# Expert weight loads and waits in quarters for every pair, last down products by rows, final norm row loaded early

## The diff under test

Every gate, up and down matrix of every pair is loaded in four quarters of 512 KB, the two experts of a pair in turn, with one semaphore for each quarter (shared by the two experts). TensorE waits for each quarter before the products that read it. In the loop the slots are refilled after the same events as before. The last pair's down products go by weight rows (f outermost, both column halves n inside); the other pairs keep their order. The final norm's row is loaded after pair 1's gate quarters. Some semaphores are merged into others; these parts of the diff are left out.

```diff
-        down_in = [[sem(f"down{e}_lo_in"), sem(f"down{e}_hi_in")] for e in range(2)]
+        up_in = [sem(f"up_quarter{q}_in") for q in range(4)]
+        down_in = [sem(f"down_quarter{f}_in") for f in range(FK)]
         slot_in = w_in_sem + [sem("w_ready4")]
         n_loads = [slot_of.count(s) for s in range(6)]
+        gate_in, gate_in0 = [slot_in[0], slot_in[1], slot_in[RING], wab_in], [16 * n_loads[0], 16 * n_loads[1], 16 * n_loads[RING], 32]
+        hidden_in = [(gate_in, gate_in0), (up_in, [0] * 4)]
...
-            def expert_load(e, s, half=None):
+            def expert_load(e, s, q):
 
                 src = (w_gate, w_gate, w_up, w_up, w_down, w_down)[s]
                 e = e + s % 2
                 src = src[e, :, :] if isinstance(e, int) else src[bass.ds(e, 1), :, :].rearrange("a d f -> (a d) f")
                 src = src.rearrange("(p k) n -> p k n", p=P)
                 if s < 4:
-                    sp.dma_start(slots[s], src).then_inc(slot_in[s], 16)
-                for n in range(2 if s >= 4 else 0):
-                    if n == half or half is None:
-                        sp.dma_start(down[s][:, 2 * n:2 * n + 2, :], src[:, 2 * n:2 * n + 2, :]).then_inc(down_in[s - 4][n], 16)
+                    sp.dma_start(slots[s][:, 2 * q:2 * q + 2, :], src[:, 2 * q:2 * q + 2, :]).then_inc(hidden_in[s // 2][0][q], 16)
+                else:
+                    sp.dma_start(down[s][:, q, :], src[:, q, :]).then_inc(down_in[q], 16)
 
             for s in range(RING + 1):
                 if s in (0, 2):
                     sp.wait_ge(out_mm, 4 + 2 * s)
-                expert_load(0, s)
+                for q in range(4):
+                    expert_load(0, s, q)
             sp.wait_ge(stat_ready, 2 + KD)
             sp.wait_ge(x_ready, 2)
-            expert_load(0, 5)
+            for q in range(4):
+                expert_load(0, 5, q)
             def pair_loads(i):
-                for s in range(4):
-                    if isinstance(i, int) and (s < 2 or i == 1):
+                for n in range(2):
+                    if isinstance(i, int) and (n == 0 or i == 1):
                         continue
-                    sp.wait_ge((gate_mm, up_mm)[s // 2], i)
-                    expert_load(2 * i, s)
-                for n in range(2):
-                    sp.wait_ge(down_mm, 3 * i - 2 + 2 * n)
+                    sp.wait_ge((gate_mm, up_mm)[n], i)
+                    for q in range(4):
+                        for s in (2 * n, 2 * n + 1):
+                            expert_load(2 * i, s, q)
+                for q in range(4):
+                    if q in (0, 2):
+                        sp.wait_ge(down_mm, 3 * i - 2 + q)
                     for s in (4, 5):
-                        expert_load(2 * i, s, n)
-
-            def quarters(i, n, src, seen, done):
+                        expert_load(2 * i, s, q)
+
+            def quarters(i, n, seen, done):
                 for q in range(4):
                     if q < 3:
                         sp.wait_ge(gate_part, seen + q)
                     else:
                         sp.wait_ge(done, i)
-                    for e in range(2):
-                        s = 2 * n + e
-                        sp.dma_start(slots[s][:, 2 * q:2 * q + 2, :], src[2 * i + e, :, :].rearrange("(p k) n -> p k n", p=P)[:, 2 * q:2 * q + 2, :]).then_inc(slot_in[s], 16)
-
-            quarters(1, 0, w_gate, 1, gate_mm)
-            quarters(1, 1, w_up, 4, up_mm)
+                    for s in (2 * n, 2 * n + 1):
+                        expert_load(2 * i, s, q)
+
+            quarters(1, 0, 1, gate_mm)
+            sp.wait_ge(x1t_mm, TT)
+            sp.dma_start(final_row, final_rows).then_inc(pc_in, 16)
+            quarters(1, 1, 4, up_mm)
             pair_loads(1)
-            quarters(2, 0, w_gate, 7, gate_mm)
+            quarters(2, 0, 7, gate_mm)
             pair_loads(2)
             with sp.Fori(EARLY + 1, NPAIR) as i:
                 pair_loads(i)
 
-            sp.wait_ge(x1t_mm, TT)
-            sp.dma_start(final_row, final_rows).then_inc(pc_in, 16)
...
             def hidden_products(i, n):
-                more = 48 * min(i, EARLY - n) if isinstance(i, int) else 48 * (EARLY - n)
-                for e in range(2):
-                    pe.wait_ge(slot_in[2 * n + e], i * 16 + 16 * (n_loads[2 * n + e] + 1) + more)
                 for k in range(KD):
+                    if k % 2 == 0:
+                        pe.wait_ge(hidden_in[n][0][k // 2], i * 32 + 32 + hidden_in[n][1][k // 2])
                     if k in (2, 4, 6) and isinstance(i, int) and i < EARLY - n:
                         last.then_inc(gate_part, 1)
                     for e in range(2):
...
             def down_products(i):
                 pe.wait_ge(at_ready, i + 1)
-                for half in range(2):
+                steps = [(f, n) for f in range(FK) for n in range(2)] if isinstance(i, int) and i == NPAIR - 1 else \
+                    [(2 * half + f, n) for half in range(2) for n in range(2) for f in range(2)]
+                for x, (f, n) in enumerate(steps):
+                    if f not in [g for g, _ in steps[:x]]:
+                        pe.wait_ge(down_in[f], i * 32 + 32)
                     for e in range(2):
-                        pe.wait_ge(down_in[e][half], i * 16 + 16)
-                    for n in range(2):
-                        for f in (2 * half, 2 * half + 1):
-                            for e in range(2):
-                                last = nc.tensor.matmul(ps[64 * e:64 * e + 64, 5 + n, :], e_act_t[:, f, 64 * e:64 * e + 64],
-                                                        down[4 + e][:, f, n * 512:(n + 1) * 512], start=(f == 0), stop=(f == FK - 1),
-                                                        tile_position=(0, 64 * e))
-                        if half or n:
-                            last.then_inc(down_mm, 1)
+                        last = nc.tensor.matmul(ps[64 * e:64 * e + 64, 5 + n, :], e_act_t[:, f, 64 * e:64 * e + 64],
+                                                down[4 + e][:, f, n * 512:(n + 1) * 512], start=(f == 0), stop=(f == FK - 1),
+                                                tile_position=(0, 64 * e))
+                    if x == 3 or f == FK - 1:
+                        last.then_inc(down_mm, 1)
```

More of the change, by code:

```diff
@@ L190, in hybrid_step @@
         wab_in = sem("wab_in")
-        h0_in = sem("h0_in")
-        s0_in = sem("s0_in")
+        states_in = sem("states_in")
         w_in_sem = [sem(f"w_ready{i}") for i in range(RING)]
@@ L195, in hybrid_step @@
         act_step = sem("act_step")
-        silu_zero = sem("silu_zero")
         silu_ready = sem("silu_ready")
@@ L384, in hybrid_step @@
         rest_dve = sem("rest_dve")
-        router_in = sem("router_in")
         rows_selected = sem("rows_selected")
@@ L400, in hybrid_step @@
         gexp_ready = sem("gexp_ready")
-        rank_mm = sem("rank_mm")
         sel_ready = sem("sel_ready")
@@ L404, in hybrid_step @@
         slots_ready = sem("slots_ready")
-        rows_mm = sem("rows_mm")
-        rows_ready = sem("rows_ready")
         cur_ready = sem("cur_ready")
@@ L588, in _ @@
             for d in range(2):
-                pool.dma_start(h_st[:, 2 * d, :], h0_ssd[d]).then_inc(h0_in, 16)
+                pool.dma_start(h_st[:, 2 * d, :], h0_ssd[d]).then_inc(states_in, 16)
             for j in range(NJ):
@@ L605, in _ @@
             pool.wait_ge(ssd_m_ready, len(SSD_UNITS))
-            pool.dma_start(router_sb, router).then_inc(router_in, 16)
+            pool.dma_start(router_sb, router).then_inc(states_in, 16)
             def inverse_step(j, n):
@@ L622, in _ @@
             for d in range(2):
-                pool.dma_start(dn_s[:, 1, d, :], s0_dn[d, :, :, :].rearrange("k h v -> k (h v)")).then_inc(s0_in, 16)
+                pool.dma_start(dn_s[:, 1, d, :], s0_dn[d, :, :, :].rearrange("k h v -> k (h v)")).then_inc(states_in, 16)
             for j in range(NJ):
@@ L694, in _ @@
             last.then_inc(stat_ready, 1)
-            pe.wait_ge(silu_ready, 1)
+            pe.wait_ge(silu_ready, 2)
             ada_products(0, 0, range(KD))
@@ L948, in state_reads @@
                         if j == 1:
-                            pe.wait_ge(s0_in, 32)
+                            pe.wait_ge(states_in, 80)
                     for h in range(4):
@@ L1120, in _ @@
                                  start=(u == 0), stop=(u == TT - 1), skip_group_check=True)
-            nc.tensor.matmul(ranks(1, TT), mask("strict_up"), any_e[:, 1:TT, :], start=False, stop=True, skip_group_check=True).then_inc(rank_mm, 1)
+            nc.tensor.matmul(ranks(1, TT), mask("strict_up"), any_e[:, 1:TT, :], start=False, stop=True, skip_group_check=True).then_inc(info_mm, 1)
             turn_h2(1)
@@ L1153, in gate_rows @@
                                                    mod[:, 5 * KD + k, i:i + 1].to_broadcast([P, P]), mask("ident"))
```

(24 more changed lines are left out.)

## What the kernel has to compute

```python
def hier_moe(h, lp):                    # t: 384 tokens x 1024; comb: weights of the chosen experts
    ...
    for grp in range(N_EXPERT_GROUPS):
        sl = slice(grp * EXPERTS_PER_GROUP, (grp + 1) * EXPERTS_PER_GROUP)
        a = jnp.einsum('td,edf->tef', t, lp['w_gate'][sl])
        u = jnp.einsum('td,edf->tef', t, lp['w_up'][sl])
        act = jax.nn.silu(a) * u * comb[:, sl, None]
        out = out + jnp.einsum('tef,efd->td', act, lp['w_down'][sl])
    ...
# x = x + gt2 * hier_moe(h);  y = rmsnorm(x, final_norm_w)
```

## Baseline

| | |
|---|---|
| median of 3 runs | 1172.71 us |
| the profiled execution: its time, its span | 1171.63 us, 1169.7 us |
| granted TensorE clock, mean | 0.961 |
| PE busy | 1037.3 us, 89% |
| DVE, ACT, POOL busy | 44%, 25%, 20% |
| HBM read, mean rate over the span | 278.12 MB, 242 GB/s |

### One profiled run, no edit

The page is one execution under the profiler, slowest core; times in us unless marked ns, Lnnn a source line. Parts: engine busy times, 40 slices in busy tenths (PEclk is TensorE's granted clock), DMA queues, the critical chain, the costliest instruction groups (busy, mean ns, idle before and its releaser), DMA issues.

```text
span 1169.7 us, 21559 instructions
## 1 busy us (share of the span) xinstructions
PE 1037.3 (89%) x9055; PEld 679.7 (58%) x9055; DVE 514.2 (44%) x1013; ACT 293.9 (25%) x663; POOL 228.9 (20%) x180
## 2 busy tenths in 40 slices
PE   2799999998898788888999799998988989999895
PEld 1599999997554577778555454443433433444342
DVE  0675776213874455667410433442332333333344
ACT  2432333434452334344100330110111111111112
POOL 0554555561141322322000200000000000000000
PEclk9899999999996999999999899999998999999998
DMA  9742423416052600100412589999999999999993
GB/s 358 255 144 73 144 97 120 144 73 243 10 207 87 253 4 4 40 3 22 144 46 99 214 307 387 407 425 427 425 426 426 424 426 426 426 425 425 426 426 126
DMA packets 54909, 279.11 MB, mean 239 GB/s; under 512 B 6712, under 2 KB 14136, under 8 KB 36016
## 3 DMA queue, kind: packets, MB, share of 16 engines
q1 hardware_dynamic: 51296, 270.12, 57.4%
q0 software_dynamic: 3536, 7.85, 1.8%
HBM read 278.12 MB, written 4.72 MB: 242 GB/s over the span
## 4 chain that ended last, share of the span: by engine, by line
PE 60%; DMA 23%; DVE 10%; ACT 3%; issue 2%; POOL 1%; SPq 1%; DVEq 0%; ACTq 0%
DMA ring_b<-in_w_up 18%; PE ps L734 18%; PE ps L1173 13%; PE ps L1003 7%; DMA ring_a<-in_w_gate 4%; PE ps L1191 2%; PE ps L675 2%; DVE temp L1793 1%; PE ps L824 1%; DMA kv<-in_pos_t 1%; PE ps L926 1%; PE ps L952 1%; PE ps L979 1%; PE ps L804 1%; PE ps L833 1%
## 5 line engine op out<-in xcount | busy, mean ns | idle before, releaser
L734 PE MATMUL ps<-h_hi,w_split 128*128 128x392 f32 x784 | 204.3, 342 | 0.6 <-POOL w_split L584 0.6
L1173 PE MATMUL ps<-ring_b,temp 128*64 128x512 f32 x512 | 124.3, 642 | 28.9 <-DMA ring_b<-in_w_up 28.9
L734 PEld LDWEIGHTS ps<-h_hi,w_split 128*128 128x128 f32 x784 | 143.6, 188 | 3.5 <-issue 2.5
L734 PE MATMUL ps<-h_lo,w_split 128*128 128x392 f32 x392 | 134.2, 342 | 0.0
L584 POOL TENSOR_TENSOR w_split<-ring_a,w_split 128x1024 fp32r<-128x1024 f32 x46 | 114.5, 2489 | 92.3 <-ACT w_split L1309 92.3
L1173 PE MATMUL ps<-ring_a,temp 128*64 128x512 f32 x512 | 114.6, 599 | 7.8 <-DMA ring_a<-in_w_gate 6.9
L1191 PE MATMUL ps<-mix,temp 128*64 128x512 f32 x256 | 112.9, 594 | 2.5 <-issue 0.7
L1191 PE MATMUL ps<-kv,temp 128*64 128x512 f32 x256 | 113.3, 596 | 0.0
L2020 DVE SCALAR_TENSOR_TENSOR temp<-temp,silu_c,ps 128x512 f32<-128x512 f32 x16 | 12.0, 747 | 227.5 <-PE ps L1173 227.5
L1173 PEld LDWEIGHTS ps<-ring_b,temp 128*64 128x64 f32 x512 | 43.7, 147 | 107.9 <-issue 107.9
L1173 PEld LDWEIGHTS ps<-ring_a,temp 128*64 128x64 f32 x512 | 42.6, 139 | 76.7 <-issue 76.5
(11 more groups left out here) (329 smaller groups left out, 1652.3 us busy)
## 6 DMA issues: line engine op xcount, KB each, us to landing
ring_b<-in_w_up SPq DMA_DIRECT2D x30, 2048.0 KB, 18.1
ring_a<-in_w_gate SPq DMA_DIRECT2D x28, 2048.0 KB, 17.3
mix<-in_w_down SPq DMA_DIRECT2D x32, 1024.0 KB, 16.4
kv<-in_w_down SPq DMA_DIRECT2D x32, 1024.0 KB, 18.5
ring_a<-in_w_in SPq DMA_DIRECT2D x11, 2048.0 KB, 7.7
ring_a<-in_w_ada SPq DMA_DIRECT2D x6, 2048.0 KB, 11.4
ring_b<-in_w_ada SPq DMA_DIRECT2D x6, 2048.0 KB, 19.1
ring_a<-in_w_gate SPq DMA_DIRECT2D x16, 512.0 KB, 6.9
```

The source lines that it names most:

```text
L734: last = nc.tensor.matmul(ps[:, 2 + n % 3, 0:ROW], w[:, k, :], h[:, k, :], start=(k == 0 and x == 0), stop=(k == KD - 1 and x == 2))
L1173: last = nc.tensor.matmul(ps[64 * e:64 * e + 64, 2 + n, :], xg_t[:, k, 64 * e:64 * e + 64], slots[2 * n + e][:, k, :], start=(k == 0), sto ...
```

## Expected

The prediction took the kernel as bound by its transfers from about 735 us to the end of the weight loads. It summed 1172.7 + 13.5 (quarters) - 6 (tail) = 1180 us, range 1167 to 1188.

## Measured

The edit cost 1.0% of the run time.

| | before | after |
|---|---|---|
| median | 1171.26 us (4 runs, 1168.2 to 1173.03) | 1185.92 us (4 runs, 1182.66 to 1186.41) |
| the profiled execution: its time, its span | 1171.63, 1169.7 us | 1186.41, 1184.4 us |
| packets on the hardware queue over the span | 51296 | 85568 |

The changed kernel is slower: the ratio is 1.0101 with a 95% interval of 1.0075 to 1.0127, that is 9 to 15 us; the medians are 14.7 us apart.

What follows compares the result with a forecast made beforehand.

Steps and rivals of the forecast that it cites:

- Bound by transfers: From about 735 us to the end of the weight loads, transfers set the time: 426 GB/s, all DMA engines busy.
- The price of quarters: Expert weight stream, 735 to 1148 us: 413 GB/s instead of 426 in 512 KB quarters, 13 to 14 us more.
- The tail: Last pair: TensorE follows the stream closely, 1.8 us of down products remain behind the last landing; 6 us gained.
- The first pairs: Start of the stream: no loss in the sum beyond the norm row's zero, at most 1.2 us more.
- The norm row: Final norm row's 0.5 MB load, moved to the first pairs with slack soon after: zero, at most 1.2 us more.
- the merged semaphores: Semaphores merged into others: counted as nothing.
- the strongest rival: Stream stays at 426 GB/s, tail's 6 us and a microsecond or two gained: 1165 us; faster by over 0.5% had 0.19.

## Looking back

### Why the prediction was right on the side and short on the size

The main cause of the loss is the packet size of the expert weight loads. Cutting every matrix into quarters by rows makes each contiguous run of a partition 4 KB where it was 16 KB (gate, up) or 8 KB (down). The stage of the experts is bound by the transfer engines, and the same engines, fully busy, moved 410 GB/s instead of 426. This is shown from both sides: the kernel before with 4 KB packets as its one change ran at 410 GB/s and took 1191.26 us, 1.0141 times its time before; the changed kernel with its 24 transfers per pair kept, but in packets of 16 KB, ran at 428 GB/s and was back at 1176.05 us, 1.0004 times.

Point by point:

- **Bound by transfers: right.** From 750 to 1130 us the DMA share is 1.01 before and 1.03 after, and the rate falls while TensorE's granted clock rises from 0.97 to 1.00.
- **The price of quarters, 13.5 us: right in kind, a little small.** It was taken from 10 us in which the kernel before loaded pair 1's up weights in quarters, at 413 GB/s. The whole stream ran at 409 to 410, and grew by 15.4 us between the two traces; the kernel before with its packets cut to 4 KB lost 1.41% by its runs, some 16.5 us. The ten microseconds had no packets of the gathers' queue, and later stretches have; whether this is the difference was not tried. Ten microseconds gave the sign and nine tenths of the size. That it came so near is in part luck: the same ten microseconds after the change, with the norm row's load among them, read 407 GB/s.
- **The tail, 6 us back: right in kind, 4.7 us.** The prediction held that with waits by quarters TensorE follows the stream closely, and that with down products by rows a fourth of them, 1.8 us, remains behind the last landing. So it came: in the trace after, 1.96 us of down products lie behind the last landing, where before nearly all of the 7.10 us did. TensorE had been idle for 0.20 us when it started them. The stream and TensorE's own work since the last gate bytes thus come out together, and down weights that land still earlier would have gained at most about that 0.2 us. What the prediction left open is in which pairs the waits by quarters count. The last pair alone in quarters and by rows saves nothing (1.0008 times the time before): it took 26.9 us as always. In the changed kernel TensorE reaches that pair's gate products 6.9 us ahead of its last gate bytes (1141.41 against 1148.26), before 0.6 us ahead. So only a fourth of the gate products, 1.94 us, lies behind these bytes instead of all 7.09 us: 5.1 us less, of which 0.4 us is lost again to the end of the down products. A slower stream alone doesn't bring TensorE so far ahead: at the same 410 GB/s with waits for whole matrices it waited 1.5 to 1.8 us for gate bytes near the end, and the last pair took 26.9 us. The traces therefore put the gain down to the waits by quarters in the pairs ahead; no run has these alone, and what the order by rows is worth was not tried alone either.
- **The first pairs, counted as zero: 3.9 us in the two profiled executions, not shown to belong to the change.** The granted clock of 715 to 720 us is 0.66 before, and 0.50, the lower of the two levels (1.2 of 2.4 GHz), after; the gathered rows were turned in 1.97 us instead of 1.16 us, pair 1's gate products took 9.55 us instead of 8.44 us, and pair 2's gate loads, which wait for these products, were issued at 723.0 instead of 719.8 us. Neither the packets nor the waits of the change are needed for it. The changed kernel with the loads of before in the middle pairs shows 0.50, 1.97 and 9.31 us, and its time is that of before. The kernel before with nothing but its packets cut to 4 KB shows 1.97 and 9.46 us. The granted clock falls to 0.50 at that place in all six profiled executions, and only its start and length differ. The start of the first gate products alone moves between 682 and 688 us over them, so a few microseconds of any single comparison belong to the execution. Why the clock falls there stays open.
- **The norm row, counted as zero, and the merged semaphores: right**, within the 0.3% of the changed kernel with the loads of before in all pairs but the last. The row did not fall into the slack that was named for it (720 to 725 us): it was issued at 693.94 us, just ahead of pair 1's up quarters, and still cost nothing that the runs show.

The clock rows of 715 to 720 us, before, after, and with the loads of before in the middle pairs:

```profile
715.00:720.00 5.00, 4.10 (x16) 1.66 (x16) 2.52 (x7) 1.62 (x3) 1.22 (x2) 0.66 0.98 409
```

```profile
715.00:720.00 5.00, 4.10 (x18) 3.34 (x20) 1.98 (x8) 1.54 (x3) 0.89 (x2) 0.50 1.03 410
```

```profile
715.00:720.00 5.00, 4.10 (x16) 2.83 (x18) 2.75 (x9) 1.62 (x3) 1.23 (x2) 0.50 1.01 421
```

The step that fell short is therefore the sum 13.5 - 6 = 7.5 us. The measured difference is 11.8 us by the ratio, with an interval of 9 to 15 us, and 14.7 us by the medians. Between the traces the stream cost 1.9 us more than forecast, the tail gave 1.3 us less, and 3.9 us came from the first pairs. The runs agree without the last term: 16.5 us for the packets less 4.7 us for the tail is 11.8 us. Had the strongest rival held (413 GB/s belongs to the start of the stream, not to the packets), the rate would have stayed at 426.

### What to carry to other kernels

When a stage is bound by transfers, look first at the contiguous run of a partition in each packet and only then at when data arrives: here 4 KB instead of 16 and 8 KB cost 4% of the rate, and arriving in finer pieces gave back less than a third of that. Where finer transfers are wanted, cut them by partitions, which keeps the packets long (512 KB transfers with 16 KB packets ran at 428 GB/s), as long as the consumer can do with that; TensorE's products over all partitions can't start on such a part. A shorter wait in the last round is worth something only if the engine is waiting there. If it comes late to that round, look at the waits of the rounds ahead; here the traces point to them, but no run tried them alone.

### What the runs showed of the hardware

**A fixed cost for each packet fits four rates.** The rates of 850 to 1000 us:

| gate and up packets, down packets | GB/s | by the fit |
|---|---|---|
| 16 KB, 16 KB | 428 | 428 |
| 16 KB, 8 KB (before) | 426 | used |
| 4 KB, 4 KB | 410 | used |
| 2 KB, 4 KB | 395 | 395 |

Writing time per byte as a constant plus a cost per packet, 1/410 - 1/426 over the difference in packets per KB (0.25 - 0.083) gives an estimated 0.56 ns per packet for the core, or 9 ns on each of 16 engines, and an estimated 434 GB/s for endless packets. The two lines not used for it come out to the digit; 395 GB/s had been worked out ahead of the run. The Trainium skill, page "DMA: Bandwidth & Descriptors", section "Where 436 GB/s comes from", puts the ceiling at the SBUF ports at 435 GB/s; the estimate lies within 1 GB/s of it. The same page's table of specifications calls 512 B the smallest transfer for line rate. The runs here show that well above it a size still matters: packets of 2 and 4 KB lose 8% against packets of 16 KB (395 against 428 GB/s). Its rule, in the section "Bandwidth", of batching DMAs to 1 MiB or more, given there for transfers that GpSimd issues, wasn't needed here: 512 KB transfers behind a full queue ran at 428 GB/s.

**With small packets the issuing engine is held up.** SyncE's queue, from the timelines, between 903 and 928 us, of before, of after (three lines, the first from 708 us, when the queue was less full), of the kernel before with 4 KB packets, and of the changed kernel with 16 KB packets:

```profile
916.90 0.38 SPq L526 DMA_DIRECT2D kv<-in_w_down  x1
```

```profile
708.67 0.43 SPq L522 DMA_DIRECT2D kv<-in_w_down  x1
...
903.46 9.75 SPq L520 DMA_DIRECT2D ring_a<-in_w_gate  x8
...
927.16 1.03 SPq L522 DMA_DIRECT2D kv<-in_w_down  x1
```

```profile
904.71 2.32 SPq L528 DMA_DIRECT2D kv<-in_w_down  x1
```

```profile
922.19 0.54 SPq L522 DMA_DIRECT2D mix<-in_w_down  x1
```

One issue of 512 KB in 4 KB packets takes 1.03 us, longer than one of 1024 KB before (0.38 us), and a gate set of eight took 9.75 us. That is why the chain that ended last shows 28% SyncE queue on the page after, where it showed 23% DMA before. This is a symptom and not the cause. At 708 us, when transfers landed 8 to 10 us after their issue, the same issue took 0.43 us, so SyncE can issue more than twice as fast as the bytes moved. And in 850 to 1000 us an up transfer landed 15.3 us after its issue, while 512 KB take 1.28 us at 410 GB/s: some twelve transfers lay ahead of each, and the engines did not run dry.
